# TensorE's eight experts written out instead of looped, the other engines unchanged

## The chip, the cores and the metric

One core of a Trainium2 chip. The metric is the device time of one execution in microseconds (us), of which the median of three runs is given. A profiled execution, which is one more run, gives the rows quoted here. Engines are called PE (TensorE), DVE (VectorE), ACT (ScalarE), POOL (GpSimd) and SP (SyncE, which here issues transfers). PEld is PE's loading of the stationary operand of a matmul, which overlaps the matmuls.

## The reference

A two-layer encoder trunk over 256 tokens of width 1024, all in float32. The change lies in the last sub-layer, a mixture of eight experts of which every token uses two:

```python
def moe_swiglu(h, w_router, w_gate, w_up, w_down):
    logits = (h @ w_router).astype(jnp.float32)
    top_val, top_idx = lax.top_k(logits, TOP_K)          # TOP_K = 2 of 8
    top_w = jax.nn.softmax(top_val, axis=-1)
    gates = jnp.sum(jax.nn.one_hot(top_idx, N_EXPERTS, dtype=jnp.float32) * top_w[..., None],
                    axis=-2).astype(h.dtype)
    y = jnp.zeros_like(h)
    for e in range(N_EXPERTS):
        y = y + gates[..., e:e + 1] * swiglu(h, w_gate[e], w_up[e], w_down[e])
    return y
```

`swiglu` is `(silu(h @ w_gate) * (h @ w_up)) @ w_down`. Each expert has three weight matrices of 1024 x 2816. Before this come, in layer 0, gated linear attention beside attention into memory tokens and a dense SwiGLU, and in layer 1 forgetting attention beside memory attention; after it a final RMSNorm.

## The kernel before

Everything up to the router (some 590 us) is straight code on every engine. The expert stage is different: each engine has its own function `experts(k)` with a body `turn`, one turn for an expert. Experts 0 to 6 are a loop over a register (`Fori(0, NE - 1)`, `NE` = 8, so seven iterations), and expert 7 is a second, written-out copy of the body with `final=True`, in which the work for the following expert is left out. SP (line 528), ACT (827), DVE (1355) and PE (1827) each loop by themselves and meet only in semaphores; POOL's eight experts are straight code. The inner loop over the chunks of an expert, `for j in range(NJ)`, is unrolled when the program is built, also inside the loops' bodies.

An expert works on up to 96 gathered tokens (`CAP`), as three tiles of 32. Its 2816 hidden columns are taken in six chunks, five of 512 and one of 256 (`WIDTHS`); a step of a turn is one chunk. A step of PE is, in this order:

- `gate_up_first` of the **following** chunk (line 1723): 64 matmuls, for the first 64 tokens. In the last step (j = 5) that is chunk 0 of the next expert; step 0 of a turn begins with chunk 1 of its own expert.
- `turn_hidden` of the present chunk (lines 1743 and 1745): transposes of the hidden values.
- `gate_up_second` of the following chunk (line 1733): up to 64 matmuls for the last 32 tokens.
- `down` of the present chunk (lines 1759 and 1762), summed in PSUM over the whole expert.

Three small tasks for the next expert stand between the steps: `sum_rows` after step 1 (line 1769), `sum_places` after step 2 (line 1777) and `turn_tokens` after step 3 (line 1789).

ACT applies silu (line 788), copies the turned hidden values (line 813) and, at an expert's end, the expert's output out of PSUM (line 802). DVE multiplies gate and up (line 1302) and builds the tables of rows and places (from line 1265). POOL gathers the next expert's tokens and writes the outputs to a buffer in DRAM with indirect transfers (lines 857 and 866).

SP loads the weights with `load_gate_up` (line 502, a gate and an up transfer of 2 MB each for a wide chunk) and `load_down` (line 512, 2 MB). Both go through rings of three slots. A load of chunk j + 3 waits until PE has finished chunk j, `gate_up_second` for the one ring and `down` for the other; as SP works in order, one down load and the gate and up loads of one chunk further are issued together at each step's end, about two steps before PE needs them.

After `experts(0)` each engine reaches `overflow` (line 427): it reads whether an expert has more than 96 tokens and, only then, runs `experts(1)` and `experts(2)`. With the given inputs it does not, and jumps over them. SP, DVE and ACT then read the expert rows back, add them to the stream and apply the last norm.

Of the kernel before, what the change touches and what calls it, by code (L numbers as in the profile page):

```python
# [30 lines left out]
NE = 8  # L31
# [107 lines left out]
def program(nc, a, table, params, out):  # L139
    at, ncols = constant_columns()  # L140
    ctx = ExitStack()
    with ctx:
# [8 lines left out]
        def sem(name):  # L151
            if name not in sems:
                sems[name] = ctx.enter_context(nc.semaphore(name))
            return sems[name]
# [186 lines left out]
        def last_read(eng, b):  # L341
            eng.wait_ge(sem(f"bank{b}_read"), fills[b])
# [1032 lines left out]
        def _(pe):  # L1375
# [339 lines left out]
            def gate_up_first(n, j):  # L1715

                width, half, wt = WIDTHS[j], WIDTHS[j] // 2, gate_up_view(j)
                gate_up_arrived(pe, n, j)
                dst = psum[A_BANK + j % 2][:, 0:width].rearrange("p (a n) -> p a n", a=2)
                for c in range(KC):  # L1720
                    for q in range(4):
                        t, hh = divmod(q, 2)
                        last = mm(own(dst, q), e_xT[:, c, TILE * t:TILE * t + TILE], wt[:, :, c, half * hh:half * hh + half],  # L1723
                                  start=(c == 0), stop=(c == KC - 1))
                last.then_inc(sem("gate_up_full_a"), 1)

            def gate_up_second(n, j):

                wt = gate_up_view(j)
                dst = psum[B_BANK][:, 0:2 * P].rearrange("p (a n) -> p a n", a=2)  # L1730
                for c in range(KC):
                    for q in range(WIDTHS[j] // P):
                        last = mm(own(dst, q), e_xT[:, c, 2 * TILE:CAP], wt[:, :, c, P * q:P * q + P],  # L1733
                                  start=(c == 0), stop=(c == KC - 1))
                last.then_inc(sem("gate_up_full_b"), 1)

            def turn_hidden(n, j):

                blocks = WIDTHS[j] // 256
                chunks(pe, "h_a", n, j)  # L1740
                chunks(pe, "h_b", n, j)
                for jj in range(blocks):
                    nc.tensor.transpose(psum[T_BANK][:, P * jj:P * jj + P], e_h[0][:, P * jj:P * jj + P], ident)  # L1743
                o = slice(0, 64 * blocks)
                nc.tensor.transpose(psum[T_BANK][:, P * blocks:P * blocks + 64 * blocks], e_h[1][o, :],  # L1745
                                    ident[o, o]).then_inc(sem("turned"), 1)

            def down(n, j):

                blocks, wt = WIDTHS[j] // 256, d_ring[j % RING]  # L1750
                chunks(pe, "hT_ready", n, j)
                down_arrived(pe, n, j)
                for m_ in range(2 * blocks):
                    hh, jj = divmod(m_, blocks)
                    ends = {"start": j == 0 and m_ == 0, "stop": j == NJ - 1 and m_ == 2 * blocks - 1}
                    for q in range(4):
                        t, half = divmod(q, 2)
                        lo = P * jj + TILE * (2 * t + hh)
                        mm(own(psum[Y_BANK], q), e_hT[:, lo:lo + TILE], wt[:, m_, 512 * half:512 * half + 512], **ends)  # L1759
                    for q in range(4):  # L1760
                        lo = P * blocks + TILE * m_
                        last = mm(own(psum[Y_BANK + 1][:, 0:256], q), e_hT[:, lo:lo + TILE], wt[:, m_, 256 * q:256 * q + 256], **ends)  # L1762
                last.then_inc(sem("down_done"), 1)

            def sum_rows(e, n):

                pe.wait_ge(sem("perm_built"), n + 1)
                for b in range(TB):
                    last = mm(psum[X_BANK][0:CAP, 0:1], perm[:, b, :], const("places")[:, b:b + 1], start=(b == 0), stop=(b == 1))
                last.then_inc(sem("rows_summed"), 1)  # L1770

            def sum_places(e, n):

                pe.wait_ge(sem("spread_built"), n + 1)
                for i in range(2):
                    for b in range(TB):
                        last = mm(psum[X_BANK + 1][:, i:i + 1], spread[i][:, b, :], y_place[i][:, b, bass.ds(e, 1)],  # L1777
                                  start=(b == 0), stop=(b == 1))
                last.then_inc(sem("places_summed"), 1)

            def turn_tokens(n, wait=True):

                pe.wait_ge(sem("rows_gathered"), n * 16 + 16)
                pe.wait_ge(sem("rows_found"), n + 1)
                if wait:
                    pe.wait_ge(sem("places_found"), n + 1)
                for c in range(KC):
                    src = e_rows[0:CAP, :].rearrange("t (p c) -> t c p", c=KC)[:, c, :]
                    last = nc.tensor.transpose(psum[X_BANK + c // 4][:, CAP * (c % 4):CAP * (c % 4 + 1)], src, ident[0:CAP, 0:CAP])  # L1789
                last.then_inc(sem("x_turned"), 1)  # L1790

            def tokens_there(n):
                pe.wait_ge(sem("tokens_ready"), n * 2 + 2)

            def experts(k):
                def turn(e, n, final):
                    for j in range(NJ):
                        following = None if final and j == NJ - 1 else (n, j + 1) if j < NJ - 1 else (n + 1, 0)
                        if following:
                            if j == NJ - 1:  # L1800
                                tokens_there(n + 1)
                            gate_up_first(*following)
                        turn_hidden(n, j)
                        if following:
                            gate_up_second(*following)
                        down(n, j)
                        if not final:
                            if j == 1:
                                sum_rows(e + 1, n + 1)
                            if j == 2:  # L1810
                                sum_places(e + 1, n + 1)
                            if j == 3:
                                turn_tokens(n + 1)

                n = NE * k
                if k == 0:
                    for b in range(8):
                        last_read(pe, b)
                sum_rows(0, n)
                turn_tokens(n, False)  # L1820
                tokens_there(n)
                if k == 0:
                    pe.wait_ge(sem("y_placed"), 1)
                sum_places(0, n)
                gate_up_first(n, 0)
                gate_up_second(n, 0)
                with pe.Fori(0, NE - 1) as e:
                    turn(e, e + n, False)
                turn(NE - 1, n + NE - 1, True)

            experts(0)
            overflow(pe, experts)


# [23 lines left out]
```

## Time and profile before

| what | value |
|---|---|
| median of 3 runs | 1407.6 us (1403.79, 1407.6, 1426.64) |
| the profiled execution's own time | 1405.83 us |
| its span, first to last instruction | 1404.0 us |
| PE busy | 1298.6 us, 92% of the span |
| DVE, ACT, POOL busy | 267.5, 235.3, 40.0 us |
| mean granted clock of PE | 0.956 of full speed |
| moved by DMA | 360.58 MB, 257 GB/s over the span |

The span is what the rows' times count from; the execution's own time is 1.8 us longer. A busy engine bounds the time only where it is also on the chain of work that ended last. The granted clock has two levels, 0.5 (1.2 GHz) and 1.0 (2.4 GHz), and a row gives its mean over a stretch. The DMA share is the packets' time as a share of that of 16 DMA engines, and reads up to 1.04 where they are full. The expert stage runs from 591 us to the end.

### The profile page before, as it was taken

The numbers are of one execution on the slowest core, as the hardware profiler recorded it, in microseconds if no ns is written. First come the engines' busy times: TensorE is split into PE (matmuls) and PEld (weight loads), VectorE is DVE, ScalarE is ACT, GpSimd is POOL, SyncE is SP. The second block draws the span as 40 slices with busy tenths as digits, with TensorE's granted clock in tenths as the row PEclk, the third lists the DMA queues.
The fourth block names the chain that finished last, engine by engine and source line by source line (L and its number), as shares of the span: only waits on it lengthen the run. The fifth ranks groups of instructions, "written<-read, shape, count | busy, mean of one in ns | idle before, by whom it ended". The sixth has DMA issues, their size and how long they took to land.

```text
span 1404.0 us, 25112 instructions
## 1 busy us (share of the span) xinstructions
PE 1298.6 (92%) x11380; PEld 731.3 (52%) x11380; DVE 267.5 (19%) x522; ACT 235.3 (17%) x490; POOL 40.0 (3%) x46
## 2 busy tenths in 40 slices
PE   5999889999979999699899899899899899899992
PEld 4877648888868784444334334344344344344341
DVE  2235433444440051300000000000000000000002
ACT  3112323444321150100000000000000000000001
POOL 1000000000010000000000000000000000000000
PEclk9999999999978999599999999999999999999996
DMA  7442246553512256669998998998998999999952
GB/s 287 150 135 76 90 145 214 180 180 133 182 45 91 90 180 239 236 239 340 350 371 296 392 379 301 392 352 308 393 357 320 384 339 351 368 339 352 393 204 99
DMA packets 171030, 360.58 MB, mean 257 GB/s; under 512 B 4078, under 2 KB 57502, under 8 KB 169248
## 3 DMA queue, kind: packets, MB, share of 16 engines
q1 hardware_dynamic: 168032, 349.90, 69.0%
q0 software_dynamic: 2128, 5.80, 1.3%
q10 hardware_dynamic: 752, 3.06, 0.5%
q8 instruction: 104, 1.70, 0.5%
q14 instruction: 14, 0.11, 0.0%
HBM read 354.53 MB, written 5.24 MB: 256 GB/s over the span
## 4 chain that ended last, share of the span: by engine, by line
PE 91%; DVE 3%; issue 3%; DMA 2%; ACT 1%; POOL 1%; POOLq 0%; SPq 0%; DVEq 0%; ACTq 0%
PE bank L1723 23%; PE bank L1411 18%; PE bank L1733 12%; PE bank L1759 11%; PE bank L1762 5%; PE bank L1579 5%; PE bank L1581 5%; PE bank L1580 5%; PE bank L1743 1%; PE bank L1395 1%; PE bank L1467 1%; DMA x<-in_x 1%; PE bank L1789 1%; PE bank L1777 1%; PE bank L1474 1%
## 5 line engine op out<-in xcount | busy, mean ns | idle before, releaser
L1723 PE MATMUL bank<-gate_up,expert_tokens 128*32 128x512 f32 (+1 forms) x3072 | 329.0, 578 | 27.6 <-issue 27.6
L1723 PEld LDWEIGHTS bank<-gate_up,expert_tokens 128*32 128x32 f32 x3072 | 102.2, 113 | 222.2 <-issue 208.3
L1759 PE MATMUL bank<-down,expert_out 128*32 128x512 f32 x1408 | 192.5, 592 | 0.4 <-ACT expert_out L813 0.4
L1733 PE MATMUL bank<-gate_up,expert_tokens 128*32 128x256 f32 x2816 | 175.6, 380 | 0.0
L1302 DVE TENSOR_TENSOR expert_hidden<-expert_hidden,bank 128x256 f32<-128x256 f32 (+1 forms) x96 | 32.9, 342 | 656.3 <-PE bank L1745 427.0
L788 ACT ACTIVATE expert_hidden<-bank 128x256 f32<-128x256 f32 (+1 forms) x96 | 30.9, 322 | 700.6 <-PE bank L1723 546.9
L1733 PEld LDWEIGHTS bank<-gate_up,expert_tokens 128*32 128x32 f32 x2816 | 93.3, 110 | 67.1 <-issue 7.3
L1762 PE MATMUL bank<-down,expert_out 128*32 128x256 f32 x1408 | 120.4, 379 | 0.0
L1411 PE MATMUL bank<-raw,hT 128*128 128x384 f32 (+1 forms) x320 | 119.7, 534 | 0.1
L1762 PEld LDWEIGHTS bank<-down,expert_out 128*32 128x32 f32 x1408 | 49.7, 110 | 104.0 <-issue 104.0
L1411 PEld LDWEIGHTS bank<-raw,hT 128*128 128x128 f32 x320 | 60.7, 192 | 55.3 <-issue 31.4
L1579 PE MATMUL bank<-gu_hi,dense_xT_hi 128*128 128x512 f32 x176 | 71.9, 408 | 3.0 <-DVE dense_xT_lo L1119 3.0
L1581 PE MATMUL bank<-gu_hi,dense_xT_lo 128*128 128x512 f32 x176 | 70.7, 402 | 0.0
L1580 PE MATMUL bank<-gu_lo,dense_xT_hi 128*128 128x512 f32 x176 | 70.7, 402 | 0.0
L1759 PEld LDWEIGHTS bank<-down,expert_out 128*32 128x32 f32 x1408 | 49.4, 110 | 30.2 <-ACT expert_out L813 0.6
L1411 PE MATMUL bank<-hT,raw 128*128 128x256 f32 (+2 forms) x272 | 64.2, 400 | 0.0
L1411 PEld LDWEIGHTS bank<-hT,raw 128*128 128x128 f32 (+2 forms) x272 | 49.6, 184 | 14.0 <-issue 0.9
L1097 DVE TENSOR_TENSOR gu_lo<-raw,gu_hi 128x1024 fp32r<-128x1024 f32 x44 | 51.7, 1220 | 3.0 <-ACT gu_hi L560 3.0
L560 ACT ACTIVATE gu_hi<-raw 128x1024 fp32r<-128x1024 f32 x44 | 43.9, 1059 | 0.0
L1411 PE MATMUL bank<-arena,raw 128*128 128x256 f32 x192 | 41.9, 379 | 0.0
L1579 PEld LDWEIGHTS bank<-gu_hi,dense_xT_hi 128*128 128x128 f32 x176 | 33.9, 193 | 11.2 <-issue 3.4
L1579 PE MATMUL bank<-down_hi,dense_hT_hi 128*128 128x512 f32 x88 | 36.0, 409 | 3.7 <-DVE dense_hT_lo L1142 3.7
(216 smaller groups left out, 982.7 us busy)
## 6 DMA issues: line engine op xcount, KB each, us to landing
gate_up<-in_w_moe_gate SPq DMA_DIRECT2D x40, 2048.0 KB, 13.8
gate_up<-in_w_moe_up SPq DMA_DIRECT2D x40, 2048.0 KB, 18.6
down<-in_w_moe_down SPq DMA_DIRECT2D x40, 2048.0 KB, 11.0
raw<-in_w_ff_gate SPq DMA_DIRECT2D x11, 1024.0 KB, 5.7
raw<-in_w_ff_up SPq DMA_DIRECT2D x11, 1024.0 KB, 8.1
raw<-in_w_ff_down SPq DMA_DIRECT2D x11, 1024.0 KB, 9.9
raw<-in_w_in_a SPq DMA_DIRECT2D x6, 1536.0 KB, 7.1
raw<-in_w_out SPq DMA_DIRECT2D x4, 2048.0 KB, 9.0
```

Of the source, the lines that this page charges most:

```text
L560: nc.scalar.activation(dst[:, n * i:n * i + n], src[:, n * i:n * i + n], ACT.Copy).then_inc(sem(done), 1)
L788: nc.scalar.activation(e_sg[part][o, 0:half], src[o, 0:half], ACT.Silu).then_inc(sem(f"silu_{'ab'[part]}"), 1)
L1097: nc.vector.tensor_tensor(lo_[:, at_], src[:, at_], hi_[:, at_].bitcast(F32), ALU.subtract).then_inc(sem(f"{what}_split"), 1)
L1302: nc.vector.tensor_tensor(e_h[part][o, 0:half], e_sg[part][o, 0:half], src[o, half:2 * half], ALU.mult).then_inc(sem(f"h_{'ab'[part]}"), 1)
L1411: last = mm(o, lhs(c), rhs(c), start=(c == 0), stop=(c == KC - 1))
L1579: mm(o, lhs[0], rhs[0], start=first, stop=False)
L1580: mm(o, lhs[0], rhs[1], start=False, stop=False)
L1581: return mm(o, lhs[1], rhs[0], start=False, stop=last_)
L1723: last = mm(own(dst, q), e_xT[:, c, TILE * t:TILE * t + TILE], wt[:, :, c, half * hh:half * hh + half], start=(c == 0), stop=(c == KC - 1))
L1733: last = mm(own(dst, q), e_xT[:, c, 2 * TILE:CAP], wt[:, :, c, P * q:P * q + P], start=(c == 0), stop=(c == KC - 1))
L1759: mm(own(psum[Y_BANK], q), e_hT[:, lo:lo + TILE], wt[:, m_, 512 * half:512 * half + 512], **ends)
L1762: last = mm(own(psum[Y_BANK + 1][:, 0:256], q), e_hT[:, lo:lo + TILE], wt[:, m_, 256 * q:256 * q + 256], **ends)
```

## The change

In PE's program alone, the loop over experts 0 to 6 and the written-out copy for expert 7 become eight written-out copies:

```diff
                 sum_places(0, n)
                 gate_up_first(n, 0)
                 gate_up_second(n, 0)
-                with pe.Fori(0, NE - 1) as e:
-                    turn(e, e + n, False)
-                turn(NE - 1, n + NE - 1, True)
+                for e in range(NE):
+                    turn(e, n + e, e == NE - 1)
 
             experts(0)
             overflow(pe, experts)
```

`e` was a register and is now a number. PE executes the same matmuls in the same order, with the same semaphores and the same counts; the counts that it waits for and the index in `y_place` (line 1777), which were computed from the register, are now constants. The two further calls of `experts` inside `overflow` are written out as well. SP, ACT and DVE keep their loops.

## Rows read from the trace of the kernel before

**Rows 1.** The page: PE's busy time, and the chain's shares by engine.
```profile
PE 1298.6 (92%) x11380; PEld 731.3 (52%) x11380; DVE 267.5 (19%) x522; ACT 235.3 (17%) x490; POOL 40.0 (3%) x46
PE 91%; DVE 3%; issue 3%; DMA 2%; ACT 1%; POOL 1%; POOLq 0%; SPq 0%; DVEq 0%; ACTq 0%
```

**Rows 2.** Waits of PE, 602 to 1380 us: us in total, times, longest.
```profile
PE bank L1723 <- issue: 27.6, 6, 4.7
PE bank L1759 <- ACT expert_out L813: 0.4, 1, 0.4
```

**Rows 3.** The chain of waits at PE's six returns: start us, us, what.
```profile
696.43 4.65 issue
701.08 9.79 PE bank L1723 x64
...
802.03 8.77 PE bank L1723 x64
...
901.98 10.03 PE bank L1723 x64
...
1003.26 8.77 PE bank L1723 x64
...
1103.17 8.43 PE bank L1723 x64
...
1198.17 4.55 issue
1202.72 9.85 PE bank L1723 x64
```

**Rows 4.** The chain of waits, steps 0 and 1 of experts 0 and 7.
```profile
603.00 6.87 PE bank L1723 x64
...
619.09 6.87 PE bank L1723 x64
...
1299.13 6.87 PE bank L1723 x64
...
1315.23 6.87 PE bank L1723 x64
```

**Rows 5.** Stretches: A:B us, engines' busy us (count), PEclk, DMA share, GB/s.
```profile
701.10:703.00 1.90, 1.90 (x12) 0.57 (x16) 0.00 (x0) 0.00 (x0) 0.00 (x0) 0.50 1.04 392
...
711.00:752.00 41.00, 41.00 (x517) 17.24 (x519) 2.28 (x7) 3.40 (x9) 0.99 (x1) 1.00 0.99 351
752.00:782.00 30.00, 30.00 (x366) 14.07 (x360) 2.10 (x7) 2.58 (x7) 0.00 (x0) 1.00 0.84 307
...
1299.00:1331.00 32.00, 32.00 (x394) 12.79 (x390) 1.42 (x4) 3.18 (x8) 1.98 (x2) 1.00 1.04 393
```

**Rows 6.** DMA queues (packets, MB, share): 701 to 802, last row 1299 to 1331.
```profile
q1 hardware_dynamic: 15364, 34.55, 93.2%
q0 software_dynamic: 240, 0.70, 2.1%
q8 instruction: 11, 0.18, 0.8%
...
q8 instruction: 3, 0.05, 0.7%
```

**Rows 7.** Timeline of other engines at changes of expert, and landing of 1299-1302's loads.
```profile
1196.53 0.45 DVE L1265 TENSOR_SCALAR expert_out<-consts,small 128x96 f32<-128x96 f32 x2 [0.22 <-issue]
...
1299.20 0.87 ACT L802 ACTIVATE expert_out<-bank 128x512 f32<-128x512 f32 x2 [2.24 <-PE bank L1762]
...
1301.14 3.83 SPq L502 DMA_DIRECT2D gate_up<-in_w_moe_up  x1
...
1306.13 0.38 ACT L788 ACTIVATE expert_hidden<-bank 128x256 f32<-128x256 f32 x1 [6.05 <-PE bank L1723]
...
1379.24 0.61 PE L1762 MATMUL bank<-down,expert_out 128*32 128x256 f32 x8
...
DMA to landing us min/median/max: 19.0/21.1/23.2
```

## The prediction

> **What bounds the kernel now.** I read the page first, then PE's waits, the chain of waits, the stretches around the turns of the expert loop, and last what the other engines and the DMA queues do there. PE is busy 92% of the span and holds 91% of the chain that ended last [rows 1]. So an instruction or a pause of PE in the expert stage is time, and one of any other engine is not unless it is late for PE. From 602 to 1380 us PE waited for another engine once, for 0.4 us; the rest of its idle time is 27.6 us in 6 pauses ahead of line 1723, put down to "issue", which is waiting for nothing that the profile shows [rows 2]. Six is the number of times that PE goes back from the end of the loop body (7 iterations, 6 returns). The chain shows where they lie: each stands between the last `down` of one expert and the first `gate_up_first` of the next [rows 3]. At the seventh change of expert, at 1299.13, PE does the same work and waits on the same kinds of semaphore, but falls out of the loop into the straight copy for the last expert, and there is no pause [rows 4].
>
> The pause has a second cost. The 64 matmuls of that first `gate_up_first` take 8.4 to 10.0 us after a pause [rows 3] against 6.87 us at 603.00 and 1299.13 [rows 4]. The granted clock says why: 0.50, the lower of the two levels, right after the pause, and 1.00 in the stretches without one [rows 5]. What PE did before was to stand idle for 4.65 us; after 1299.13, with no idle time, it stays at 1.00.
>
> **What goes.** The six returns and what follows them. (a) Pauses: 6, 27.6 us together, 4.65 us the first and 4.55 the last [rows 2, 3]. (b) The clock: the six slow groups take 9.79 + 8.77 + 10.03 + 8.77 + 8.43 + 9.85 = 55.64 us [rows 3]; six at 6.87 us [rows 4] take 41.22; difference 14.4 us. Sum 42.0 us. A cross-reading from other rows: the first expert runs from 603.00 to 696.43, 93.43 us with neither cost. From 701.08 to 1299.13 there are six experts in 598.05 us; six of 93.43 would be 560.6, so 37.5 us are lost there, against five pauses at 4.6 (23.0) and six slow groups (14.4), 37.4 [rows 3, 4].
>
> **What the straight copy adds.** Three things, of which I cost each at nothing.
>
> Instruction fetch. The copy has 8 bodies where there were 2, but PE's instructions already come over a queue of their own in every expert: 11 packets and 0.18 MB from 701 to 802 us, and 3 in the 32 us after 1299 [rows 6]. That is a packet about every 10 us, and some 4.6 us is all that PE lost when it had to wait for one after a return, so a fetch made ahead has twice the time that it needs. That stretch is straight code with the DMA engines as full as they get (share 1.04), and PE is busy 32.00 of 32.00 us [rows 5]. The other end of the range for this term: a late fetch at 4.6 us plus 2.4 us of slow clock, 7.0 us each; I take zero because the nearest row, 1299 to 1331, has three packets and no pause.
>
> Register work. The addresses and counts made from the loop's register become constants. The gain in PE is bounded by comparing steps: 16.10 us from 1299.13 to 1315.23 in the straight copy and 16.09 us from 603.00 to 619.09 in the loop's body [rows 4]. Zero.
>
> The longer jump over the code of `overflow` at the end. PE's next place to go is the end of the program, reached while POOL writes, SP reloads and DVE adds for the 24 us from PE's last group, at 1379.24 [rows 7], to the span's end; even a 4.6 us pause is covered. Without that cover it would cost 4.6 us once.
>
> **Who is late next.** The covers that vanish are 4.6 us of pause and about 2.4 us of slow clock per turn, in which the others caught up. ACT: its copy of the finished expert starts at 1299.20 and takes 0.87 us, and it then sits until PE ends its group at 1306.13, 6 us later, in the gap-free change [rows 7]. ACT's return through its own loop is in such a stretch for the other six; even if it took the 4.6 us of PE's it would fit. DVE's first instruction after its return waits 0.22 us [rows 7]. SP: the last load issued at the change without a pause, at 1301.14, lands within 23.2 us, at 1324.3, and is first used two steps of 16.10 us after the change, at 1331.33 [rows 4, 7]: 7 us to spare. The transfers themselves have two readings. By bytes, 34.55 MB per expert [rows 6] at the 393 GB/s of a full stretch [rows 5] is 87.9 us, against the 93.43 us that PE needs. By time, the three queues' packets took 93.2 + 2.1 + 0.8 = 96.1% of 101 us [rows 6], 97.1 us; full is 1.04 here [rows 5], so 93.3 us. The margin is between 5.5 and 0.1 us per expert. I take PE as the bound: the share falls to 0.84 in mid-expert [rows 5], so that each expert starts without a backlog, and the ring holds another 7 us. But this is the thin place of the sum, and it widens the range upwards: if each of the six inner experts lacked 2 us, 12 less the ring's 7 would be 5 us.
>
> **Sum.** 1405.83 us (the profiled execution, span 1404.0 and 1.8 around it) less 42.0 is 1363.8 us. That execution is 1.8 us under the median of the runs shown (1407.6) and 2.0 over the lowest. I say 1364.
>
> **A rule against the change.** The trace has 4.6 us at each of PE's returns, and 0.22 us at DVE's [rows 3, 7]. The Trainium skill, Advanced Engine Details and Errata, section Control Flow Timing, gives about 108 ns for a compare-and-branch; by that figure alone, an estimate from that page, six returns would be worth 0.65 us and the result 1405.2. The Trainium skill, Runtime: NRT & Kernel Launch, section Instruction fetch mechanics, says that a taken branch whose target is no longer held has to fetch it first. The trace agrees with the second for PE, whose body fetches some ten packets anew each turn, and with something near the first for DVE's short body.
>
> **Rivals.**
> 1. The pause is not the return's: PE waits at the change of expert for something that the profile does not name, and a plain return costs what DVE's does, 0.22 us. Then 6 x 0.22 = 1.3 us go: 1404.5 us. For: "issue" is only the absence of a named cause. (The Trainium skill's Control Flow Timing, above, would have it so.) Against: the seventh change has the same waits and no pause, and first, last and longest pause are 4.65, 4.55 and 4.7 us [rows 2, 3], as alike as a fixed cost. 5%.
> 2. The pauses go but the clock stays low after each change: 27.6 us, 1378.2 us. Against: clock 1.00 across the seventh change [rows 5]. 3%.
> 3. The transfers become the bound. If the queue kept up only the 351 GB/s that it moved from 711 to 752 [rows 5], an expert would take 34.55 / 0.351 = 98.4 us, 5.0 more than PE needs, six times: 30 us given back, 1394 us. For: the share of that stretch is 0.99, nearly full, and the reading by time above. Against: 393 is what the queue moves around the change itself, where the most is asked of it, and no PE wait for a transfer is in the trace [rows 2]. 7%.
> 4. Slower: in straight code with the DMA engines full, a fetch made ahead comes late, in the stretches of share 1.04 around each change, where about 3 packets are fetched [rows 6]. Three late ones at 7.0 us each, at six changes, are 126 us less the 42 gained: 84 over, 1490 us. It decides from 6 late fetches on (42 / 7.0). Against: 1299 to 1331 again, and the whole inside of the loop body, which PE runs without a pause [rows 2]. 4%.
>
> **How the numbers follow.** Forecast 81%, rivals 5, 3, 7 and 4%. A measurement of this kernel tells about 2% from no change, here 28 us, so the line is at 1379.4. Faster by over 2%: forecast and rival 2, 0.84. Within 2%: rivals 1 and 3, 0.12. Slower: rival 4, 0.04. Range: the low end is the lowest run shown less 42.0, 1361.8, less the 3.8 us by which the two lower runs differ: 1358. The high end takes in rival 2, 1378.2, and a few us that the transfers may lack: 1379. It leaves out rivals 1, 3 and 4, 16%.
>
> **What would show it.** After: no idle time put down to "issue" ahead of line 1723 in the expert stage; the six groups of 64 at 6.87 us and the clock at 1.00 from 602 us to the last matmul; each expert 93.4 us; some 2 instruction packets fewer per expert; ACT's wait before line 788 shorter by some 7 us. Wrong would be: pauses that now carry DMA's name ahead of lines 1723 or 1759 (rival 3), pauses in mid-expert (rival 4), or the same six at the same places (rival 1).

## The result

The kernel after took 1386.55 us, median of four runs (1385.7 to 1387.3), against 1407.77 us before (four runs, 1403.79 to 1426.64); the ratio is 0.9858, 95% interval 0.9841 to 0.9875. The medians differ by 21.2 us and the profiled executions by 20.1, where 42 were forecast; the time is outside the stated range.

Each of the two kernels has short runs and runs that are 20 to 21 us longer, and all four of these runs of after were long, while three of the four of before were short. Compared like with like, in two later sets of runs (`again_after` and `after_fourth` below), the ratio is 0.9700 (0.9682 to 0.9718) and 0.9708 (0.9689 to 0.9727).

The profiled execution of after has its own time at 1385.7 us and a span of 1383.9. From its page, PE's busy time, the granted clock in forty slices, and the chain's shares by engine, which answer to [rows 1]:

```profile
PE 1305.6 (94%) x11380; PEld 750.9 (54%) x11380; DVE 268.4 (19%) x522; ACT 235.5 (17%) x490; POOL 40.0 (3%) x46
...
PEclk9999999999988965959999999999999999999997
...
PE 93%; DVE 3%; DMA 2%; ACT 1%; issue 1%; POOL 1%; SPq 0%; POOLq 0%; DVEq 0%; ACTq 0%
```

"issue" (time in which the engine waits for nothing that the profile shows) has gone from 3% to 1% of the chain. PE is nevertheless busy for 7.0 us more than before, although it executes the same 11380 matmuls and some 14 us of slow matmuls in the expert stage are gone. The clock's row has the place: 6 and 5 in slices 15 and 16, that is 484 to 554 us, ahead of the expert stage, where before has 9.

PE's waits in that stage, 624 to 1359 us (us in total, times, longest), against [rows 2]:

```profile
PE bank L1759 <- ACT expert_out L813: 0.4, 1, 0.4
```

The chain of waits at the starts of experts 0, 1, 2 and 7 (start us, us, what), against [rows 3, 4]:

```profile
612.05 9.04 PE bank L1723 x64
...
624.54 6.87 PE bank L1723 x64
...
717.98 6.87 PE bank L1723 x64
...
811.41 6.87 PE bank L1723 x64
...
1278.57 6.87 PE bank L1723 x64
```

PE's last group of `down` in after (start us, us, what):

```profile
1358.68 0.61 PE L1762 MATMUL bank<-down,expert_out 128*32 128x256 f32 x8
```

All six pauses are gone and each group after a change of expert takes 6.87 us. An expert takes 717.98 - 624.54 = 93.44 us. From the first step of expert 0 to PE's last group of `down` it was 1379.24 - 603.00 = 776.2 us before [rows 4, 7]; after, with that group at 1358.68, it is 734.1. The stage gained 42.1 us. But its first step begins at 624.54 and not at 603.00, 21.5 us later, and the tail behind the last group is 0.5 us longer (25.2 against 24.8): 42.1 - 21.5 - 0.5 = 20.1, which is the difference of the spans.

### The profile page after: what moved, and what is told of

Same layout as the page of the kernel before. It is cut to its first block, busy times and chain, and to the rows that moved or that the text cites. A ratio compares the mean times of both kernels' runs of the same rounds, so it can differ in the third digit from the quotient of the medians.

```text
span 1383.9 us, 24992 instructions
## 1 busy us (share of the span) xinstructions
PE 1305.6 (94%) x11380; PEld 750.9 (54%) x11380; DVE 268.4 (19%) x522; ACT 235.5 (17%) x490; POOL 40.0 (3%) x46
## 4 chain that ended last, share of the span: by engine, by line
PE 93%; DVE 3%; DMA 2%; ACT 1%; issue 1%; POOL 1%; SPq 0%; POOLq 0%; DVEq 0%; ACTq 0%
PE bank L1723 22%; PE bank L1411 18%; PE bank L1733 12%; PE bank L1759 11%; PE bank L1762 5%; PE bank L1579 5%; PE bank L1580 5%; PE bank L1581 5%; PE bank L1395 1%; PE bank L1743 1%; PE bank L1467 1%; PE bank L1665 1%; DMA x<-in_x 1%; PE bank L1474 1%; PE bank L1789 1%; PE bank L1777 1%
## 5 line engine op out<-in xcount | busy, mean ns | idle before, releaser
L1723 PE MATMUL bank<-gate_up,expert_tokens 128*32 128x512 f32 (+1 forms) x3072 | 316.3, 560 | 0.0
L1733 PEld LDWEIGHTS bank<-gate_up,expert_tokens 128*32 128x32 f32 x2816 | 93.5, 110 | 66.9 <-issue 7.3
```

## Where the other 21 us went

The code ahead of the expert stage is the same in both kernels. The stretches in which its time differs most are those of memory and forgetting attention (A:B, length, busy us of PE, PEld, DVE, ACT, POOL, granted clock, DMA share, GB/s). After:

```profile
482.00:494.90 12.90, 11.63 (x54) 9.90 (x53) 0.00 (x0) 2.38 (x5) 0.00 (x0) 1.00 0.00 0
494.90:520.00 25.10, 25.08 (x84) 21.29 (x85) 16.75 (x31) 8.92 (x33) 0.00 (x0) 0.54 0.70 252
520.00:550.00 30.00, 27.51 (x140) 27.18 (x139) 6.73 (x17) 10.56 (x40) 0.00 (x0) 0.56 0.01 2
```

Before:

```profile
480.00:498.50 18.50, 17.27 (x81) 14.85 (x79) 0.00 (x0) 3.55 (x6) 0.00 (x0) 1.00 0.00 1
498.50:520.00 21.50, 19.61 (x131) 17.53 (x132) 17.05 (x33) 15.75 (x61) 0.00 (x0) 1.00 0.82 294
520.00:550.00 30.00, 29.05 (x147) 19.26 (x147) 8.39 (x18) 5.71 (x18) 0.00 (x0) 1.00 0.65 240
```

In after, PE is busy for all of the second stretch, but does 84 matmuls in 25 us where before has 131 in 21.5: the clock is at its lower level, 1.2 GHz, for most of 55 us. What PE did before the clock fell is the same in both traces: it waited for ACT to copy the memory queries, and then began the memory scores, matmuls on 64 of the 128 rows (line 1474). The chain of waits there, of after and then of before:

```profile
493.67 0.59 ACT arena L553
...
494.27 0.60 ACT arena L553
...
494.92 5.52 PE bank L1474 x16
```

```profile
497.31 0.59 ACT arena L553
...
497.91 0.60 ACT arena L553
...
498.56 3.72 PE bank L1474 x16
```

Both idle for 1.3 us; in the one the 16 matmuls behind the wait take 5.52 us, in the other 3.72. In after the clock is still at 1.00 when PE resumes and falls some 1.7 us later, at 496.7 us.

After was not late when it got there: these matmuls begin 3.6 us earlier than in before (494.92 against 498.56). From there to the transposes that follow the attention (`TP`, line 1395) after takes 54.7 us and before 32.2, and from those to the first step of expert 0 it takes 75.0 against 72.2. So the slow stretch cost 22.4 us, what follows it 2.7 us more, and 3.6 us had been gained ahead of it: 21.5 us in all. The 3.6 us are for the most part the same kind of difference in another place: from 425 to 440 us the granted clock was 1.00 in after and 0.83 in before, in the same code.

## The experiments

### The same two kernels again

No edit. `again_after` was expected so: 

> The kernel after, unchanged, timed again. In its profile the expert stage is 42 us shorter, as forecast, but the part ahead of it is 21 us longer, with PE's granted clock at 0.50 for some 50 us of the forgetting attention, from about 496 us. Theory A (chance: the clock falls there or not from run to run, whatever the kernel): of ten or so runs, some are near 1386 us and some near 1364 us. Theory B (something of the straight program makes it fall every time): all are at 1385 to 1388 us, mean clock 0.95.

`again_before`: 

> The kernel before, unchanged, timed again with its own profile. Theory A: some runs at 1404 to 1408 us and some 21 us above, near 1427 us, as one of the first four was. Theory B: nearly all at 1404 to 1408 us; the 1426.64 us run is then something else.

Measured: after in seven runs 1385.9, 1365.96, 1386.35, 1386.52, 1365.03, 1364.57, 1363.76. Before in thirteen: eleven from 1403.02 to 1408.2 and two at 1426.56 and 1427.14. Theory A holds: both kernels have both kinds of run. The profiled execution of `again_before` was one of the long ones, 1426.56 us, and its trace has the same stretch as after's, with PE's loop in place:

```profile
494.90:520.00 25.10, 24.47 (x81) 20.73 (x82) 16.29 (x30) 9.48 (x34) 0.00 (x0) 0.55 0.70 252
520.00:550.00 30.00, 27.64 (x141) 27.31 (x139) 7.16 (x17) 10.55 (x40) 0.00 (x0) 0.56 0.00 1
```

The share of long runs was followed in two more sets of runs.

`after_third`: 

> The kernel after a third time, beside the fills on the same chip: of eleven runs so far seven were 21 us above the other four. If the long time is drawn from run to run, both are seen again, near 1365 and near 1386 us; before is at 1404 to 1408, with about one in four at 1427.

`after_fourth`: 

> The kernel after once more, for the share of long runs: 10 of 17 so far were near 1386 and 7 near 1365 us; of the kernel before 13 of 46 were near 1427. If the share is the same for both kernels, about four in ten here are long; if the straight code has more of them, six in ten.

They gave three long runs of six and two of six. All runs of the unchanged kernels together, those of before from `again_before`, from the first result and from the sets run beside the experiments:

| kernel | runs | short ones: count, median (range) | long ones: count, median (range) |
|---|---|---|---|
| before | 64 | 42, 1407.31 (1403.02 to 1411.72) | 22, 1426.96 (1425.87 to 1428.6) |
| after | 23 | 11, 1365.03 (1360.81 to 1366.25) | 12, 1386.39 (1384.9 to 1387.3) |

No run lies between. Short against short the change is worth 42.3 us, long against long 40.6. The profiled execution of `after_third` is a short one, and its row for the same stretch has the clock of before:

```profile
494.90:520.00 25.10, 21.98 (x139) 19.15 (x137) 17.04 (x33) 15.85 (x58) 0.00 (x0) 1.00 0.71 252
```

Its span is 1363.8 us. Whether straight code has long runs more often, 12 of 23 against 22 of 64, these counts don't settle: in single sets before had from 2 of 13 to 9 of 18, a wider spread than lies between the kernels.

What decides a run is open. The three long profiles (`after`, `again_after`, `again_before`) begin the memory scores early, at 494.9 to 495.5 us, and most short ones late (498.56 in before, 499.65 in `after_third`, 501.0 in `pairs` below). But the profile of `after_fourth` is a short run that begins them at the same time as `again_before`, a long one. The first row is of `again_before`, the second of `after_fourth`:

```profile
495.53 5.48 PE bank L1474 x16
...
495.53 3.72 PE bank L1474 x16
```

So an early start goes with the fall in these profiles, but does not settle it.

### Filling the waits in which the clock falls

`fill_after`:

```diff
             columns_by("MQ1", hT2, weights(pe, "fmq"), [0, P], P)
+            free(pe, "N0")
+            for _ in range(6):
+                mm(bank("N0")[:, 0:256], const("ident"), const("levels")[:, 0:256], start=True, stop=True)
             read(pe, "MQ1"), read(pe, "KM1"), read(pe, "VM1")
```

> The kernel after, with six matmuls of 128x256 on constants put into the 1.29 us in which PE waits for ACT ahead of line 1474; they write a bank that the next job overwrites. Theory A1 (the idle time ahead of line 1474 is what lets the clock fall): the clock stays at 1.00 until the bank transposes of line 1688, the front is 21 us shorter and the time is near 1364 us in every run. Theory A2 (the small matmuls of lines 1474 to 1665, on 64 and 66 of 128 rows, let it fall): still 1386 us in most runs, give or take 1 us.

Measured 1378.95 us in four runs that differ by 0.7 us: neither of the two numbers. The stretch from 499 to 503 us, with the fill and the memory scores, kept its clock:

```profile
499.00:503.00 4.00, 4.00 (x19) 3.25 (x18) 0.76 (x2) 2.02 (x3) 0.00 (x0) 1.00 0.77 221
519.00:521.00 2.00, 2.00 (x17) 2.00 (x17) 0.88 (x3) 2.00 (x9) 0.00 (x0) 0.77 0.00 0
```

It fell behind the next wait instead (second row), in which PE stands idle for 1.56 us until ACT has copied, ahead of the transposes of head 3. Theory A1 was right on the first wait and had overlooked the second. The same second wait, of 1.6 us, is also in the short runs without a fill, and there the clock stays at 1.00 behind it (`after_third`, above): why it fell there with the first fill is open. So the second wait was filled too.

`fill_two` puts the loop over `mm` into a helper, `warm(dst, count)`, and adds a second fill:

```diff
+            free(pe, "N0")
+            warm(bank("N0")[:, 0:256], 6)
...
             for h in range(FH):
+                if h == 3:
+                    warm(bank("FO0")[:, 192:256], 10)
                 free(pe, f"PF{h}")
```

> The kernel after with two fills: the six matmuls on constants ahead of line 1474 of the run before this, and ten of 128x64 into an unused part of bank FO0 while PE waits 1.56 us ahead of the transposes of head 3 (line 1688), where the clock fell at 519 us in all four runs with the first fill alone. If idle time ahead of small matmuls is what lets the clock fall, it now stays at 1.00 to about 560 us and every run is at 1364 to 1366 us, 13 to 15 us under the first fill alone and with no run 21 us above. If the small matmuls do it by themselves, some runs are still 14 to 21 us above.

Measured 1365.64 us (six runs, 1361.62 to 1367.78), no long run. Each call is two matmuls, so the first fill took 2.59 us in a wait of 1.29. `fill_two_half` has 3 and 6 calls in place of 6 and 10.

> The kernel after with the same two half-size fills. If they still keep the clock at 1.00, every run is at 1362 to 1366 us, the same as after's short runs or 1 us under the larger fills. If half the size leaves enough idle time for the clock to fall, some runs are at 1379 or 1386.

Measured 1364.28 us (six runs, 1361.5 to 1366.22), again no long run. And the same two fills in the kernel with PE's loop, `fill_two_loop`:

> PE's loop as before, with the two fills of the forgetting attention at half their size (3 and 6 calls; each call turned out to be two matmuls, 2.6 us where 1.3 was wanted). It measures the change without the slow stretch of the front on either side. If the loop costs 42 us and the fills keep the clock, every run is at 1403 to 1408 us with none near 1427, and the straight kernel with the same fills is 42 us less.

Measured 1407.76 us (ten runs, 1403.91 to 1409.3), none long, while of the 18 runs of before beside it nine were. Its waits still have the six pauses:

```profile
PE bank L1732 <- issue: 27.8, 6, 4.7
```

So in 22 runs with both waits filled, over three kernels, there was no long one (nor in the 12 runs of the two versions with more fills below), against 34 of 87 of the two unchanged kernels. In the three long runs that were profiled the clock fell behind the first of these waits; with both filled it stayed at 1.00 there, and with that difference taken away from both sides the change is worth 1407.76 - 1364.28 = 43.5 us. The ratios against the short runs of before were 0.9999 (0.9987 to 1.0012) and 0.9701 (0.9681 to 0.9721).

### Fewer returns

`pairs`:

```diff
-                for e in range(NE):
-                    turn(e, n + e, e == NE - 1)
+                with pe.Fori(0, 3) as e:
+                    turn(2 * e, 2 * e + n, False)
+                    turn(2 * e + 1, 2 * e + n + 1, False)
+                for e in (6, 7):
+                    turn(e, n + e, e == NE - 1)
```

> PE's loop has two experts in its body and three iterations, experts 6 and 7 are straight: 2 returns in place of 6 (before) and 0 (after). If each return costs 7.0 us (4.6 of pause, 2.4 of slow clock), its expert stage takes 14 us more than after's and 28 less than before's, with two pauses of 4.6 us. If the front of the program is at the slow clock as in after, 1400 us; if not, 1378 us. Rival (the pause is a cost of any long program with a loop): four or six pauses.

Measured 1380.57 and 1379.12 us in two runs, 1400.47 and 1401.99 in two others. PE's waits in the expert stage, and the chain at the first return:

```profile
PE bank L1723 <- issue: 9.2, 2, 4.6
```

```profile
792.22 4.62 issue
796.84 9.21 PE bank L1723 x64
```

Two pauses, and 1379.8 - 1365.0 = 14.8 us over after's short runs, or 7.4 us for each return. The cost goes with the number of returns.

### Returns by themselves

`bodies` has six loops of PE ahead of expert 0, of matmuls on constants, added to the kernel after:

```diff
+                if k == 0:
+                    for body, count in ((8, 7), (60, 4), (120, 4), (240, 4), (480, 3), (600, 3)):
+                        with pe.Fori(0, count) as i:
+                            for _ in range(body):
+                                mm(psum[Y_BANK][:, 0:64], const("ident"), const("levels")[:, 0:64], start=True, stop=True)
```

> The kernel after with six short loops of PE put ahead of expert 0, of nothing but matmuls of 128x64 on constants: bodies of 8, 60, 120, 240, 480 and 600 matmul calls, each some 4 instructions on the queue (32, 240, 480, 960, 1920, 2400), with 7, 4, 4, 4, 3 and 3 iterations. Theory (the pause is the fetch of a body that is no longer held): no pause above 0.3 us at the short bodies' returns, 4 to 5 us at those of 2400, as with the 2250 of an expert; where it begins says how much PE holds. Rival (every return of PE's costs 4.6 us): 4.6 us at each of the 19 returns, the shortest body's too.

There were 19 returns and one pause, at the first return of the body of 480 calls:

```profile
1094.93 5.47 PE bank L1831 x49
1100.40 1.58 issue
1101.99 8.15 PE bank L1831 x37
```

The rival (every return costs 4.6 us) is out: the 15 returns of the bodies of up to 240 calls show nothing. What the queue that carries PE's instructions did is plainer than the pauses. The rows are of 613 to 973 us (bodies of 60 and 120 calls, four times each, and of 240, most of its four times), 973 to 1100 (the rest of that, and 480 the first time), 1300 to 1510 (480, the third time) and 2030 to 2280 (600, the third time); packets, MB, share:

```profile
q8 instruction: 7, 0.11, 0.1%
...
q8 instruction: 8, 0.13, 0.4%
...
q8 instruction: 9, 0.15, 0.3%
...
q8 instruction: 9, 0.15, 0.2%
```

In the first stretch PE ran 3226 matmuls and as many weight loads, 6452 instructions, on 7 packets of 16 KB; in the last 1176 and 1179, on 9. At 2355 / 9, some 260 instructions to a packet, 6452 would need 25. So a body of 960 instructions (240 calls) is still held at its return and none of it is fetched again, while one of 1920 is fetched anew in its third pass as in its first, as an expert's 2250 are. That much of the theory is shown. Its number is not: 1.58 us where 4 to 5 were expected, and no pause at the last three returns.

The traces say more on the pause. In each of the six pauses of before exactly one packet moved on that queue, 1.5 to 2.0 us after the pause began. At the first return (pause from 696.43 to 701.08) it moved at 698.3, and PE resumed 2.7 us later. In `bodies` the nearest packet moved at 1099.3, which is 1.1 us before PE fell idle, and PE again resumed 2.7 us later, at 1101.99. The rows are of 696.43 to 701.08 in before, and of 1099.3 to 1099.4 in `bodies`:

```profile
q8 instruction: 1, 0.02, 1.5%
...
q8 instruction: 1, 0.02, 74.5%
```

So the way from this packet to PE's next matmul was as long in both, and the whole difference of 3 us is that in `bodies` the packet moved earlier against the end of PE's work. Whether that is because the DMA engines were idle (share 0.00, against 1.04 around a change of expert [rows 5]) or because PE had more work in hand was not tried by itself. Why the last three returns have no pause was not tried either; PE was at the lower clock there, and its work lasted longer.

### Filling the other waits of the front

`fill_all` adds fills to `fill_two` at the dense layer's last chunk, the two norms ahead of the shared keys, the norm ahead of the router, the choice of experts and the first gather:

```diff
+                if fc == NF - 1:
+                    warm(bank(f"G{fc}_0")[:, 0:256], 16)
                 read(pe, f"T{fc}")
...
                 for b in range(TB):
+                    if fill_in:
+                        warm(bank(fill_in)[:, 0:256], 12)
...
+            warm(bank("RL")[:, 0:256], 13)
             transposes("TR", xs, "ffn1_ready")
...
+            warm(bank("POS")[:, 0:256], 11)
             pe.wait_ge(sem("chosen"), 1)
...
                 sum_rows(0, n)
+                if k == 0:
+                    warm(psum[Y_BANK][:, 0:256], 30)
```

> The same with fills in PE's other long waits too: the last hidden chunk of the dense layer (3.7 us), the two norms ahead of the shared keys (2.4 and 2.9 us), the norm ahead of the router (3.0), the choice of experts (2.4) and the first gather (6.9). The groups behind them run at 0.50 today: the dense layer's last twelve (some 2.2 us), the forget gates' 32 (3.4), some of the key projection (3.1), the router's 32 (3.4), its transposes (2.0) and the first gate_up_first (1.6 to 2.2). If the clock stays up behind each, 14 to 17 us less than with two fills: 1348 to 1351 us. If the fills only take time, 1365 us or a little more.

Measured 1374.24 us (six runs, 1369.97 to 1376.18): the miss that showed the fills to be twice as long as meant. `fill_all_half` has 8, 5 and 6, 6, 5 and 15 calls, with the halved first two.

> All the fills at half size, so that they end with the waits that they fill. The full-size ones took some 21 us more than the waits and still raised the mean clock from 0.965 to 0.980 for 1374 us; without the excess 1351 to 1356 us. If the clock needs the excess, 1360 us or more.

Measured 1356.96 us (six runs, 1354.41 to 1359.71), ratio to before's short runs 0.9648 (0.9628 to 0.9667). It is the fastest version here: 8 us under after's short runs, 29 under its long ones, 50 under before's short ones. Of the 9 to 14 us hoped for (1351 to 1356 us), part was not had, because behind some fills the clock falls all the same. Its stretches from 400 to 440 us, then those of after's short run:

```profile
400.00:412.00 12.00, 11.49 (x53) 9.12 (x52) 6.72 (x11) 3.69 (x6) 1.10 (x2) 1.00 0.39 131
412.00:425.00 13.00, 12.39 (x63) 11.03 (x63) 7.10 (x13) 6.04 (x12) 5.74 (x2) 0.75 0.01 1
425.00:440.00 15.00, 15.00 (x70) 13.15 (x70) 0.00 (x0) 2.37 (x4) 0.00 (x0) 0.99 0.06 11
```

```profile
400.00:412.00 12.00, 8.16 (x24) 6.17 (x24) 5.11 (x9) 2.62 (x5) 0.55 (x1) 0.72 0.39 131
412.00:425.00 13.00, 9.41 (x47) 9.11 (x47) 7.33 (x11) 4.68 (x11) 6.29 (x3) 0.58 0.00 1
425.00:440.00 15.00, 15.00 (x58) 12.78 (x58) 0.64 (x4) 2.91 (x5) 0.00 (x0) 0.79 0.00 1
```

From 412 to 425 PE does transposes and the forget gates' matmuls of 12 columns. The clock was 0.75 with the fills and 0.58 without (0.50 in the profile of `after_fourth`, also a short run).

## Why the prediction was wrong

**The step that failed** is the sum, in what it left out. It took 42.0 us off the time of one profiled execution and treated the rest of the program as a constant. That rest had a second value, 20 to 21 us longer, and one of the three runs shown (1426.64) was it: it lay 19 us above the next, with nothing between. The prediction named the 1407.6 and the 1403.79 and passed over it. With that second value in it, the forecast would have been 1364 or 1385 us, and a range up to 1379 could not hold the time 8 times in 10. What the runs showed in place of the constant: 22 of 64 runs of before and 12 of 23 of after are the long ones, and in the three of them that were profiled TensorE's clock falls to 0.50 behind a 1.3 us wait in attention. That all four first runs of after were long is chance as far as these counts show.

**The sign and size in the case measured.** The prediction gave 0.84 to faster by over 2%. The first four runs give 1.4%, because long runs of the one were set against mostly short ones of the other.

**What goes: (a) and (b).** 42.0 us forecast, 42.1 measured in the expert stage of the first profile, 42.3 between short runs and 40.6 between long ones. The six pauses and the six slow groups both went; `pairs` shows that both come with the return.

**Instruction fetch at nothing.** No pause within an expert. The instruction queue over the expert stage, 602 to 1379 us of before and then 624 to 1358 of after:

```profile
q8 instruction: 82, 1.34, 0.7%
...
q8 instruction: 70, 1.15, 0.6%
```

That is 12 packets fewer for six returns, two for each, as forecast; they may have been fetched past the loop's end or over again. At a change of expert without a return the packet comes ahead of need: the last one before 717.98 in after moved at 716.4. The Trainium skill, Runtime: NRT & Kernel Launch, section Instruction fetch mechanics, says that instructions are fetched ahead in order and that a taken branch to a target no longer held has to wait for it. The trace agrees: one packet moves within each of the six pauses, `bodies` has 7 packets for 6452 instructions of bodies that are held, and one for about every 260 in longer ones.

**Who is late next.** Nobody. The stretch of expert 1 shows how near the transfers came:

```profile
717.90:811.40 93.50, 93.50 (x1133) 40.08 (x1129) 6.32 (x22) 7.87 (x21) 3.03 (x3) 1.00 1.02 380
```

The DMA share is 1.02 over the whole expert, where 1.04 is full, and PE was busy for all of it. Of the two readings of the margin, 5.5 us by bytes and 0.1 by time, the second was the nearer: (1.04 - 1.02) / 1.04 of 93.5 us is 1.8. A further gain of PE's in this stage would soon meet the transfers. The prediction took PE as the bound because the share falls to 0.84 in mid-expert [rows 5]. That held for the loop; in after the same part of an expert (769 to 799 us) has 0.99, so this reason for a margin had nearly gone, though no wait came of it.

**ACT's wait** before line 788 was to be some 7 us shorter per change. In total, over the stage, it went from 537.7 to 495.6 us, 42.1 for six changes or 7.0 each.

**The rivals.** 1 (the pause stays), 3 (transfers), 4 (late fetches) did not happen. Rival 2 had the right suspect, the clock, in the wrong place: it stayed at 1.00 through the expert stage (624.5 to 1358.6 us) and fell in attention, in code that the change does not touch. The clock of the stretches ahead of the change was in the page (7, 8 and 5 in slices 12, 13 and 17 of before), and no row of it was read for whether it would come out the same in another run.

## What to carry to other kernels

Where TensorE runs a loop whose body is longer than it holds (1920 and 2250 instructions were fetched anew here; 960 were held), look at the chain for a pause put down to "issue" at each return and a slow group behind it; together they cost 7 us each here, and a body of two turns left two of the six before any full unrolling. Before forecasting a few per cent, look at the single runs, not at the median alone: one run apart from the rest can be a second value of the whole program, and a waiting TensorE in front of small matmuls is a place to look for it. Matmuls without use, put into such a wait and no longer than it, removed the long runs here at no cost that the runs show (1364.28 us against 1365.03); put into the first of the two waits alone, they gave 1378.95.

## What the runs showed of the hardware

- The same program, 23 times or 64 times, falls into two groups 20 to 21 us apart. In the profiled ones the difference is whether the granted clock goes from 1.00 to 0.50 some 1.7 us after one 1.3 us wait of TensorE. What decides it from run to run is open. After the fall the clock averaged 0.54 and 0.56 over the next 55 us of small matmuls and transposes, with PE busy nearly all the time (25.08 of 25.10 us, then 27.51 of 30.00).
- In `bodies` the clock fell at the one pause of 1.58 us and did not come back in 1178 us of unbroken matmuls of 128x64, while ahead of the pause the same matmuls had run at 1.00 for 495 us. Both levels held under the same load. It came back within the first group of `gate_up_first` behind them (8.32 us for the 64, the next group 6.87). The rows ahead of the pause and behind it:

```profile
600.00:1095.00 495.00, 495.00 (x4470) 492.00 (x4462) 1.88 (x8) 0.66 (x2) 0.00 (x0) 1.00 0.03 9
...
1102.00:2280.00 1178.00, 1178.00 (x5524) 1177.86 (x5528) 0.00 (x0) 0.00 (x0) 0.00 (x0) 0.50 0.00 1
```

- With the DMA engines full, a return to a body that must be fetched cost 4.6 us of pause; with them idle, 1.58 us once, at the full clock, and nothing three times, at the lower one. Where there was a pause, PE resumed 2.7 us after the instruction packet nearest to it.
